# Sixteen modulation chunks: from TensorE in the last attention to VectorE in the first feed-forward

**Profiler page.** How to read it: one execution, slowest core, us unless ns; L and a number is a source line. 1 busy time by engine, 2 the same in 40 slices (tenths; PEclk the granted TensorE clock), 3 DMA queues, 4 the chain that set the end, 5 groups by cost and what they waited for, 6 DMA issues and landing times. The chain is left out here.

```text
span 1843.8 us, 23805 instructions
## 1 busy us (share of the span) xinstructions
PE 1742.7 (95%) x9717; PEld 1066.8 (58%) x9718; DVE 799.2 (43%) x1123; ACT 504.0 (27%) x648; POOL 88.6 (5%) x101
## 2 busy tenths in 40 slices
PE   6999999999999989999899989899899999999999
PEld 6874763333333323333233333597799988569998
DVE  6878652212211212112121212566864467766454
ACT  4325411000010000001000000534644454555442
POOL 8400000000000000000000000202000000000000
PEclk9999999999999999999999999999999999999999
DMA  8779799999999999999999999964465545776551
GB/s 297 285 267 320 292 402 427 427 428 428 426 429 426 428 428 427 428 428 427 427 429 427 429 428 426 330 212 164 160 229 185 192 148 184 276 273 207 191 193 50
DMA packets 134512, 598.12 MB, mean 324 GB/s; under 512 B 17472, under 2 KB 17632, under 8 KB 109584
## 3 DMA queue, kind: packets, MB, share of 16 engines
q1 hardware_dynamic: 126912, 591.45, 81.1%
q10 hardware_dynamic: 6704, 3.15, 0.6%
q0 software_dynamic: 800, 2.11, 0.4%
HBM read 595.58 MB, written 1.11 MB: 324 GB/s over the span
## 5 line engine op out<-in xcount | busy, mean ns | idle before, releaser
L175 DVE TENSOR_TENSOR wl<-raw,wh 128x2048 fp32r<-128x2048 f32 x125 | 284.9, 2310 | 79.3 <-ACT wh L169 79.1
L169 ACT ACTIVATE wh<-raw 128x2048 fp32r<-128x2048 f32 x126 | 237.1, 1915 | 162.3 <-PE banks L217 101.9
L1540 DVE COPY hid<-banks 128x512 f32<-128x512 f32 x32 | 22.1, 691 | 505.8 <-PE banks L1487 505.8
L252 PE MATMUL banks<-xth,wh 128*128 128x256 f32 x800 | 225.1, 281 | 4.6 <-DVE xtl L690 3.8
L252 PE MATMUL banks<-xth,wl 128*128 128x256 f32 x800 | 224.1, 280 | 0.0
L252 PE MATMUL banks<-xtl,wh 128*128 128x256 f32 x800 | 224.1, 280 | 0.0
L1487 PE MATMUL banks<-moe_halves,xs 128*64 128x512 f32 x832 | 188.1, 597 | 10.1 <-DMA moe_halves<-in_w_exp_in 10.1
L252 PEld LDWEIGHTS banks<-xth,wh 128*128 128x128 f32 x800 | 150.9, 189 | 5.7 <-issue 4.7
L252 PEld LDWEIGHTS banks<-xth,wl 128*128 128x128 f32 x800 | 151.2, 189 | 0.0
L252 PEld LDWEIGHTS banks<-xtl,wh 128*128 128x128 f32 x800 | 150.6, 188 | 0.3
L1487 PEld LDWEIGHTS banks<-moe_halves,xs 128*64 128x64 f32 x832 | 56.4, 137 | 127.4 <-issue 101.7
(11 more groups left out here) (408 smaller groups left out, 2327.2 us busy)
## 6 DMA issues: line engine op xcount, KB each, us to landing
moe_halves<-in_w_exp_in SPq DMA_DIRECT2D x52, 2048.0 KB, 42.2
raw<-in_mlp_w SPq DMA_DIRECT2D x64, 1024.0 KB, 6.4
moe_left<-in_w_exp_in SPq DMA_DIRECT2D x26, 2048.0 KB, 39.3
raw<-in_w_exp_in SPq DMA_DIRECT2D x25, 2048.0 KB, 43.5
moe_halves<-in_w_exp_out SPq DMA_DIRECT2D x24, 2048.0 KB, 44.2
raw<-in_ada_w SPq DMA_DIRECT2D x38, 1024.0 KB, 7.2
moe_gates<-in_w_exp_in SPq DMA_DIRECT2D x13, 2048.0 KB, 40.9
raw<-in_w_exp_out SPq DMA_DIRECT2D x13, 2048.0 KB, 41.7
```

Of the source, the lines that this page charges most:

```text
L169: act.activation(c.wh[:, slot], c.raw[:, slot], ACT.Copy).then_inc(c.high_ready, 1)
L175: dve.tensor_tensor(c.wl[:, slot], c.raw[:, slot], c.wh[:, slot].bitcast(F32), ALU.subtract).then_inc(c.low_ready, 1)
L252: mm = pe.matmul(out, w[:, slot, k, cols], x[:, k0 + k, :], start=first and k == 0 and j == 0 and b % 2 == 0, stop=last and k == CK - 1 an ...
L1540: dve.tensor_copy(c.hid[:, 1, :], c.bank[hid_banks(c, par) + 1]).then_inc(it.up_kept, 1)
```

**Starting point.**

| | before |
|---|---|
| device time, median of 3 | 1846.93 us (1846.5 to 1847.19) |
| span of the profiled execution | 1843.8 us (its own device time is not listed apart) |
| TensorE busy | 1742.7 us, 95% |
| VectorE busy | 799.2 us, 43% |
| ScalarE busy | 504.0 us, 27% |
| first feed-forward | about 1332 to 1514 us of the span |
| projections | about 1514 to 1590 us |
| last attention: loop, then output product | about 1590 to 1628, and 1628 to 1654 us |
| second feed-forward | about 1654 us to the end |

**Computes.**

```python
c_act = jax.nn.silu(c)
for layer in range(DEPTH_2):
    mod = c_act @ ada_w[layer] + ada_b[layer]
    shift1, scale1, gate1, shift2, scale2, gate2 = jnp.split(mod[:, None, :], 6, axis=-1)
    h = rms_norm_2(x, norm_mix[layer]) * (1.0 + scale1) + shift1
    ...
    y = mixer_conv_hgrn(...) if layer % 2 == 0 else mixer_stick_breaking(h, w_qkv[j], q_norm[j], k_norm[j], w_out_c[j])
    x = x + gate1 * y
    h = rms_norm_2(x, norm_mlp[layer]) * (1.0 + scale2) + shift2
    x = x + gate2 * (jnp.square(jax.nn.relu(h @ mlp_w1[layer])) @ mlp_w2[layer])
```

**Modification.** The 16 chunks leave the ring and the attention. In the first feed-forward they are loaded into two buffers of their own, and VectorE multiplies each row block by the vector's value of its partition and adds it into one 128x512 sum per panel. In the projections, eight matmuls with a selector of ones (one column of 32) add each panel's sum over the partitions, into the row of that panel; four panels at a time go to the four column groups. Fold, bias, turn into columns, and store follow in the projections, too, and the gate rows are loaded from there. The loops of the load queue and of VectorE in the first feed-forward are unrolled. The core of the diff:

```diff
 SECOND = (("w_in_ab_2", 14), ("mod1c", PANEL * SCAN_MOD - BEFORE), ("w_out_ab_2", 4), ("mlp0", 32),
-          ("w_qkv_2", 12), ("out_c_first", 2), ("mod1b", PANEL * STICK_MOD), ("out_c_last", 2), ("mlp1", 32))
+          ("w_qkv_2", 12), ("out_c_first", 2), ("out_c_last", 2), ("mlp1", 32))
...
+def mod_take_dve(c, dve, j):
+
+    if j >= PANEL * STICK_MOD:
+        return
+    p, h = j // PANEL, j % PANEL
+    dve.wait_ge(c.given_loaded[j % 2], 16 * ((GIVEN + j) // 2 + 1))
+    for k in range(CK):
+        scale, rows, total = c.silu[:, h * CK + k, PANELS - 1:PANELS], c.late_in[:, j % 2, k], c.late_sums[p]
+        if h == 0 and k == 0:
+            x = dve.tensor_scalar(total, rows, scale, None, ALU.mult)
+        else:
+            if k == 0:
+                dve.wait_ge(c.given_taken, GIVEN + j)
+            x = dve.scalar_tensor_tensor(total, rows, scale, total, ALU.mult, ALU.add)
+        if k < CK - 1:
+            linked(c, dve, x)
+    x.then_inc(c.given_taken, 1)
...
+def mod_select_pe(c, pe, part):
+
+    pe.wait_ge(c.given_taken, GIVEN + part.chunks)
+    pe.wait_ge(c.silu_zero, 5)
+    for first in range(0, part.count, CK):
+        for g in range(CK):
+            p = first + g
+            mm = pe.matmul(c.bank[part.bank][g * GROUP:g * GROUP + GROUP, :],
+                           c.selector[:, STICK_MOD - 1 - p:STICK_MOD - 1 - p + GROUP], c.late_sums[p],
+                           start=first == 0, stop=first + CK == part.count, skip_group_check=True)
+    mm.then_inc(c.given_added, 1)
...
 # phase_mlp, load queue of layer 0
+            mod_take_load(c, sp, 0)
+            mod_take_load(c, sp, 1)
+            for n in range(LOADED, n_chunks + LOADED):
+                load_chunk(c, sp, W + n, (W + n) % RING, static_source(c, W + n))
+                q, j = n // QUARTER, n % QUARTER
+                for late in {7: (2, 3), 1: (-1,), 3: (0,), 5: (1,)}.get(j, ()):
+                    mod_take_load(c, sp, 5 * q + late)
...
 # phase_mlp, VectorE
                     low_of(2 * p + 2)
                     low_of(2 * p + 3)
+                    for late in ((0, 1), (2,))[p]:
+                        if not last_phase:
+                            mod_take_dve(c, dve, 5 * i + late)
...
                 for j in range(6, 10):
                     low_of(j)
+                    if not last_phase and j % 2:
+                        mod_take_dve(c, dve, 5 * i + 3 + j // 9)
...
 # phase_qkv, TensorE
             for h in range(2):
                 first_panel(1, h)
+            mod_select_pe(c, pe, part)
...
+                if p == 1:
+                    mod_fold_pe(c, pe, part)
+                if p == 2:
+                    mod_turn_pe(c, pe, part, 2)
...
 # phase_stick, TensorE
-                mod_chunk(c, pe, part, u)
...
-            mod_fold_pe(c, pe, part)
...
-            mod_turn_pe(c, pe, part, 2)
```

More of the change, by code:

```diff
@@ L484, in phase_in @@
     c_loaded = c.sem("c_loaded")
-    silu_zero = c.sem("silu_zero")
+    silu_zero = c.silu_zero = c.sem("silu_zero")
     silu_step = c.silu_step = c.sem("silu_step")
@@ L504, in phase_in @@
     outs = [c.qka[:, 0], c.qka[:, 1], c.va, c.qkb[:, 0], c.qkb[:, 1], c.vb]
-    given_loaded = [c.sem(f"given_loaded{i}") for i in range(2)]
+    given_loaded = c.given_loaded = [c.sem(f"given_loaded{i}") for i in range(2)]
     c.given_taken = c.sem("given_taken")
-    given_added = c.sem("given_added")
+    given_added = c.given_added = c.sem("given_added")
     selector = c.mod_cols[:, 1, 0:PANELS - 1 + GROUP]
@@ L1953, in make_second @@
     c.first_ss = c.sb("first_ss", [P, TT], ctx=c.two)
+    c.selector = c.sb("late_selector", [P, STICK_MOD - 1 + GROUP], ctx=c.two)
     c.x_ready = c.sem("x_ready")
@@ L2019, in static_source @@
                 return ada_source(c, 1, BEFORE + k)
-            if name == "mod1b":
-                return ada_source(c, 1, SCAN_MOD * PANEL + k)
             if name in ("mlp0", "mlp1"):
@@ L2038, in taken_whole @@
         if k < count:
-            return k >= 0 and name in ("mod1b", "mod1c")
+            return k >= 0 and name == "mod1c"
         k -= count
@@ L2728, with mod_take_load @@
 QUARTER = 8
+def mod_take_dve(c, dve, j):
[14 more added lines that the diff above has]
+    x.then_inc(c.given_taken, 1)
+def mod_take_load(c, sp, j):
+    if j >= PANEL * STICK_MOD:
+        return
+    if j >= 2:
+        sp.wait_ge(c.given_taken, GIVEN + j - 1)
+    sp.dma_start(c.late_in[:, j % 2], ada_source(c, 1, SCAN_MOD * PANEL + j)).then_inc(c.given_loaded[j % 2], 16)
+def mod_select_pe(c, pe, part):
[8 more added lines that the diff above has]
+    mm.then_inc(c.given_added, 1)
 def make_mlp(c):
@@ L2752, in phase_mlp @@
         al = c.sb(f"act_l{layer}", [P, KT, S], F32R, ctx=local)
+        if layer == 0:
+            c.late_in = c.sb("late_in", [P, 2, CK, COLS], ctx=local)
+            late = c.sb("late_sums", [P, STICK_MOD - 2, COLS], ctx=local)
+            c.late_sums = [late[:, p] for p in range(STICK_MOD - 2)] + [c.gate[:, 0, h * COLS:h * COLS + COLS]
+                                                                        for h in range(2)]
         def panel_banks(p):
@@ L2761, in load, with _ @@
                            mlp_source(c, layer, i + q, j))
[L2763 to L2769, removed]
-                    load_chunk(c, sp, W + n, (W + n) % RING, static_source(c, W + n))
+            if last_phase:
+                with sp.Fori(0, QUARTERS - 1) as i:
+                    for j in range(LOADED, QUARTER):
+                        load(i, 0, j)
+                    for j in range(LOADED):
+                        load(i, 1, j)
+                for n in range(n_chunks - QUARTER + LOADED, n_chunks):
+                    load_chunk(c, sp, W + n, (W + n) % RING, static_source(c, W + n))
+                return
+            mod_take_load(c, sp, 0)
[5 more added lines that the diff above has]
+                    mod_take_load(c, sp, 5 * q + late)
+        @block.gpsimd
+        def _(pool):
+            if layer == 0:
+                pool.memset(c.selector[:, :], 0.0).then_inc(c.silu_zero, 1)
+                pool.wait_ge(c.silu_zero, 4)
+                pool.memset(c.selector[:, STICK_MOD - 1:STICK_MOD], 1.0).then_inc(c.silu_zero, 1)
         @block.scalar
@@ L2820, in quarter @@
                     low_of(j)
-            with dve.Fori(0, QUARTERS - 1) as i:
-                quarter(i, True)
+                    if not last_phase and j % 2:
+                        mod_take_dve(c, dve, 5 * i + 3 + j // 9)
+            if last_phase:
+                with dve.Fori(0, QUARTERS - 1) as i:
+                    quarter(i, True)
+            else:
+                for i in range(QUARTERS - 1):
+                    quarter(i, True)
             quarter(QUARTERS - 1, not last_phase)
@@ L2898, in phase_qkv @@
         squared = c.h[:, :, :].rearrange("p m n -> p (m n)")
+        part = ModPart(c, 1, SCAN_MOD, STICK_MOD, 4, c.late_sums[1][0:STICK_MOD], c.late_sums[0], "mod1b_")
         def split_with(p):
@@ L2906, in _ @@
             load_static(c, sp, LOADED, 2 * panels + RING)
+            sp.wait_ge(c.mod_stored, part.stored)
+            gate_load(c, sp, 1)
         @block.gpsimd
@@ L2925, in _ @@
                     high(c, act, W + n)
+                if p == 1:
+                    act.wait_ge(c.given_added, GIVEN // PANEL + 1)
+                    mod_bias_load(c, act, part)
+                if p == 4:
+                    mod_store_act(c, act, part)
                 if p in (1, 3):
@@ L2948, in _ @@
                     low(c, dve, W + n)
+                if p == 1:
+                    dve.wait_ge(c.given_added, GIVEN // PANEL + 1)
+                    dve.tensor_copy(part.sums, c.bank[part.bank]).then_inc(c.summed, 1)
+                if p == 2:
+                    mod_bias_dve(c, dve, part)
+                if p == 3:
+                    mod_keep_dve(c, dve, part, 2)
                 dve.wait_ge(c.used, W + 2 * p + 2)
@@ L2994, in _ @@
                     pe.wait_ge(normed, t + 1)
+                    if t == 0:
+                        pe.wait_ge(c.mod_kept, 3)
                     for k in range(KT):
@@ L3014, in phase_stick @@
     c.chunk += 2
-    W = c.chunk + PANEL * STICK_MOD
+    W = c.chunk
     units = SB
@@ L3036, in phase_stick @@
         at = c.sb("weights_t", [P, 2, 512], ctx=local)
-        mod_rows = c.sb("mod1b_rows", [STICK_MOD, COLS], ctx=local)
-        part = ModPart(c, 1, SCAN_MOD, STICK_MOD, 7, mod_rows[:, :], rest[:, 0].rearrange("p j s -> p (j s)"), "mod1b_")
         def width(u):
@@ L3050, in _ @@
         def _(sp):
-            load_static(c, sp, RING - 2, part.chunks + 2 + LOADED)
-            sp.wait_ge(c.mod_stored, part.stored)
+            load_static(c, sp, RING - 2, 2 + LOADED)
         @block.gpsimd
@@ L3127, in _ @@
         def _(act):
-            mod_bias_load(c, act, part)
             def split(u):
@@ L3159, in _ @@
                     key(u - 1)
```

(8 more changed lines are left out.)

**Estimate beforehand.** It took TensorE to bound the first feed-forward and projections, and a ring of TensorE, ScalarE and VectorE the last attention's loop. Loop -4.7 and selecting matmuls +2.0 gave -2.7 us: 1844.2 us, range 1841.0 to 1848.0.

**Effect.** New time over old: 1.006, so slower.

The changed kernel takes 1858.07 us (median of 4 runs, 1857.02 to 1859.67), the kernel before 1846.82 us beside it: 11.25 us more, a ratio of 1.006 with a 95% interval of 1.0047 to 1.0072. The span of the profiled execution grew from 1843.8 to 1856.7 us.

The account below looks back on a forecast made before the run.

Parts of the forecast that it names:

- Without the chunk that transpose comes sooner and VectorE becomes the limit at 4.27 us: Last attention's loop: VectorE's 0.74 us wait ends, so two units take 4.27 us, say 4.4 with handovers, not 5.01.
- the 4.7 us: Last attention's loop: gain from taking the chunks out, about 4.7 us over seven pairs of units.
- The price of the clock: Attention: TensorE idles, clock falls, 26 us of matmuls behind the loop run partly at half speed; about 1855 us; slower 0.13.
- Nothing lands on the path: First feed-forward: VectorE's 44 us of multiply-adds and the chunks' 16 MB of loads fit beside TensorE at no cost.
- By the sum VectorE had room: First feed-forward: 11 us of added VectorE work per quarter against 22 us idle in a 45 us stretch.
- The projections' term: Projections: eight selecting matmuls cost 2.0 us in full, TensorE being busy 75.07 of 76.00 us.
- set off against the attention's tail: Fold and turn into columns leave the attention's tail and come back in the projections: nothing in sum.

**Why the prediction was wrong.**

The prediction gave 1844.2 us, 2.7 less than before, in a range of 1841.0 to 1848.0. Measured were 1858.07 us, 11.25 more. The main cause: the chunks had cost the attention next to nothing (1.57 us), and with them went the work that kept TensorE's clock up, so that the attention ran at half clock from 1600 to 1644 us; to that came 3.9 us of a stall in the first feed-forward and 5.1 us in the projections. With the clock held by idle matmuls (products that nobody reads), the chunks taken two places later in VectorE's order and the modulation's bias added earlier, the same change took 1845.61 us, beside 1845.19 for the kernel before.

- **The step that failed first: "Without the chunk that transpose comes sooner and VectorE becomes the limit at 4.27 us".** The prediction took 4.7 us off the attention's loop of 16 units (a unit is two heads and one tile of 128 tokens, and each held one chunk). It saw VectorE idle 0.74 us in 5.01 before each wide scan and put it down to the chunk that stood ahead of the transposes on TensorE. But the transposes also stand behind the value product of the unit before, in TensorE's program order, and that waits for VectorE's low part of a still earlier unit, which VectorE takes only after its scans and product. This ring takes 5.02 us for two units with the chunks or without: with the clock at 1.00 and no chunk in the loop, the 0.74 us of idle were still there and the period was 5.03 us. With the 16 chunks left out of the kernel altogether it stayed at 5.02 us. From unit 0 to unit 14 the loop then took 33.99 us in place of 35.56: of the 4.7 us 1.57 were to be had, nearly all at its two ends and none from the period.
- **The price of the clock was seen as a rival, given too little chance (0.13 for all ways to slower) and looked for in the wrong place.** The prediction's way to slower was that the clock falls because TensorE idles in the loop, and that the 26 us of matmuls behind the loop then run at half speed for a part: about 1855 us. The clock did fall, to 0.50 from 1600 us on. But the loop itself paid most: 39.72 us from unit 0 to unit 14, where the same loop with the clock held took 33.99, so 5.73 us; behind the loop only the first half of the output product paid, 1.38 us. That 1855 came near is luck in part, since it holds neither of the other two stalls. The idle time was also set too low: the prediction left TensorE about 7.5 us of work in 10, but four chunks of 1.00 us out of a full 10 leave 6, and with no chunk in the loop and the clock still up the trace shows 2.86 in 5.00. Two things brought the clock down. The wait at the loop's start was 2.05 us in place of 0.91, because the first chunk no longer stood there, and the loop had too little work: with idle matmuls at the start alone, the clock fell about 7 us after them; with idle matmuls in the loop alone, it fell at the start and came back in about 3.5 us; with both it kept 1.00. That two levels of the clock were seen and that work brings the upper one back fits the Trainium skill, "TensorE: Matmul & The Clock Gate", section "Part 1: The HAM clock gate (the "warmup" mystery)", which says that the throttled state is the default and activity releases it; this case's rows agree on the release, from 0.50 back to 1.00 with two idle matmuls in each unit.
- **"Nothing lands on the path" was wrong for the first feed-forward.** By the sum VectorE had room: 38.09 us busy in a later stretch of 45, and TensorE full there. In the first quarter the first chunk's load was issued behind the ring's loads and landed 7.7 us later, VectorE stood 4.25 us before it with the squares and the next weight split behind, TensorE waited 2.16 us, and behind that wait the clock was low for some 3.5 us: 3.92 us in all. With every chunk taken two places later, and all 64 multiply-adds still there, the stage took 182.6 us as before. It was a matter of order, not of load.
- **The projections' term was mis-sized.** The eight selecting matmuls took 1.85 us, near the 2.0 us that were worked out. But the fold (the matmul that adds the four column groups, 1.0 us) and the turn (the panels made into columns, 0.4 us), which were set off against the attention's tail, came with 1.21 us of TensorE waiting for the bias on VectorE. The stage grew by 5.05 us in place of the 3.3 us (selection, fold and turn) that the prediction's terms imply there; with the bias added one panel earlier the wait was gone and it grew by 3.74.

With TensorE's three waits (2.16, 1.21 and 2.05 us) gone and the clock held, the trace gives the sum that the prediction should have had: 1.56 us less in the loop, 1.32 less in the tail without fold and turn, 3.74 more in the projections, and so nothing gained.

What stays open: how much of the 3.56 us by which the kernel without any chunk was faster is due to the chunks. In the trace the changed stages show 1.46. The loop in which the transposes go ahead of the value product was not run without chunks and without idle matmuls; whether the clock would hold there is not known.

**What to carry to other kernels.**

Before work is taken off an engine that stands full in a loop, follow the loop's ring through the program order of every engine: two limits can have the same height, and then the one that is lowered gives nothing. Here the moved chunks gained only when the transposes were put ahead of the value product as well, which shortened the ring from 5.02 to 4.53 us and, with the selecting matmuls put at the attention's start, where TensorE was idle, made the kernel 0.26% faster than before (1840.55 us beside 1844.75). The same turn of the order with the chunks still in the loop gained nothing (1845.55 beside 1845.19). Work that looks free to remove may be what holds the clock: add up what is left for TensorE in the loop, and what stands at its start. Work added to a half-idle engine belongs behind what the critical engine waits for next, and its first load has to be issued before that engine comes to it.

**What the runs showed of the hardware.**

- The granted clock fell to its lower level, 0.50, after waits of TensorE of 2.05 and 2.16 us, and also in a loop without such a wait, where TensorE had been busy 2.86 of 5.00 us. It came back within about 3.5 us when two idle matmuls were added to each unit of about 2.5 us; the two show as 0.71 us of busy time.
- At half clock the loop lost far less than half: 5.73 us for two units in place of 5.02. TensorE's part of the ring grew from 1.04 to 1.75 us; the rest of it runs on VectorE and ScalarE.
- With idle matmuls of 31 columns of zeros as weights the clock held in the loop, as with those of 128 columns of the identity (1.00 in either; the loop with the zeros was the one turned to 4.53 us).
- VectorE took 0.76 us for each 128x512 multiply-add of a modulation chunk, with a scalar per partition, and 0.49 us without the addition.
